# Branch stages of a two-block transformer kernel: half the silu columns and all gate columns by seven block products for eight

**Trace summary.** The page is one execution under the profiler, slowest core; times in us unless marked ns, Lnnn a source line. Parts: engine busy times, 40 slices in busy tenths (PEclk is TensorE's granted clock), DMA queues, the critical chain, the costliest instruction groups (busy, mean ns, idle before and its releaser), DMA issues. The chain is left out here.

```text
span 3261.7 us, 43914 instructions
## 1 busy us (share of the span) xinstructions
PE 3018.8 (93%) x16017; PEld 2468.3 (76%) x16017; DVE 2053.0 (63%) x3748; ACT 1407.3 (43%) x2790; POOL 1151.4 (35%) x1293
## 2 busy tenths in 40 slices
PE   6999989989999899798999999998889888999998
PEld 5678867756887667687887887788877788788787
DVE  6889976676998756676773014677857787301244
ACT  3357557224664662335663211455434543321232
POOL 2226532232463224421004242245443355524331
PEclk8999999999999999899999999998999999999999
DMA  8412333541233344410002114123241232412342
GB/s 294 136 56 88 113 107 115 168 161 39 72 97 115 101 153 148 131 39 1 1 11 94 44 60 145 34 58 91 68 124 47 58 99 78 156 49 101 116 155 71
DMA packets 229609, 309.41 MB, mean 95 GB/s; under 512 B 41199, under 2 KB 142447, under 8 KB 227217
## 3 DMA queue, kind: packets, MB, share of 16 engines
q1 hardware_dynamic: 216722, 281.43, 27.9%
q10 hardware_dynamic: 12672, 25.17, 2.1%
HBM read 244.01 MB, written 62.52 MB: 94 GB/s over the span
## 5 line engine op out<-in xcount | busy, mean ns | idle before, releaser
L1017 PE MATMUL psum<-qs,hT 128*128 128x512 f32 x1248 | 284.5, 390 | 2.1 <-POOL qs L1102 2.1
L1017 PEld LDWEIGHTS psum<-qs,hT 128*128 128x128 f32 x1248 | 233.8, 188 | 52.6 <-POOL qs L1102 4.2
L2769 PE MATMUL psum<-bhsa,bringa 128*128 128x512 f32 x1056 | 241.7, 391 | 2.7 <-POOL bringa L2830 2.7
L2769 PE MATMUL psum<-bhsn,bringn 128*128 128x512 f32 x1056 | 241.1, 390 | 2.4 <-DVE bhsn L2851 1.5
L2769 PEld LDWEIGHTS psum<-bhsa,bringa 128*128 128x128 f32 x1056 | 199.2, 189 | 44.7 <-issue 3.1
L2769 PEld LDWEIGHTS psum<-bhsn,bringn 128*128 128x128 f32 x1056 | 197.9, 188 | 45.0 <-DVE bmixn L2891 2.2
L3148 PE MATMUL psum<-hTs,cws 128*128 128x512 f32 x960 | 230.2, 396 | 0.0
L3148 PEld LDWEIGHTS psum<-hTs,cws 128*128 128x128 f32 x960 | 179.3, 190 | 36.3
L1182 DVE TENSOR_SCALAR_CACHE_REDUCE junk<-score,cand 128x384 uint8<-128x384 f32 x248 | 186.8, 810 | 2.2
L1897 PE MATMUL psum<-w_out,oys 128*128 128x512 f32 x768 | 180.4, 397 | 6.8 <-POOL oys L1964 4.5
L1897 PEld LDWEIGHTS psum<-w_out,oys 128*128 128x128 f32 x768 | 146.6, 192 | 40.7 <-POOL oys L1964 5.8
(11 more groups left out here) (563 smaller groups left out, 7164.4 us busy)
## 6 DMA issues: line engine op xcount, KB each, us to landing
stg<-in_w_in SPq DMA_DIRECT2D x88, 256.0 KB, 2.7
score<-in_w_ada SPq DMA_DIRECT2D x32, 512.0 KB, 3.9
pj<-ptmp ACTq DMA_DIRECT2D x64, 256.0 KB, 2.1
dlb<-blocks SPq DMA_DIRECT2D x32, 512.0 KB
dlb<-in_w_in SPq DMA_DIRECT2D x20, 512.0 KB, 3.8
wa<-in_w_ada SPq DMA_DIRECT2D x8, 1024.0 KB, 12.2
ostg<-in_w_out SPq DMA_DIRECT2D x16, 512.0 KB, 6.0
x<-ozb SPq DMA_DIRECT2D x16, 512.0 KB, 3.0
```

The lines of the kernel that those rows point to most:

```text
L1017: mm = pe.matmul(bank(m), lhs, rhs, start=(first and x == 0), stop=(last and x == 2))
L2769: mm = pe.matmul(ps[:, m, :], w[:, a, fs], h, start=(j == 0 and x == 0), stop=(j == KC - 1 and x == 2))
```

**Timings so far.**

| What | Value |
|---|---|
| Median of 3 runs | 3271.2 us (3266.68 to 3271.27) |
| The profiled execution's own time | 3263.46 us |
| Its span in the profile | 3261.7 us |
| PE busy | 3018.8 us, 93% of the span |
| VectorE, ScalarE, GpSimd busy | 63%, 43%, 35% |
| Mean granted TensorE clock | 0.971 |

**Computes.**

```python
h = rms_norm(x, norm_pre[i])
(aq, ak, av, az, dq, dk, dv, db, da, dz, gate_att, gate_dn) = split_cols(h @ w_in[i])
...
y_att = (o_att * jax.nn.silu(az)) @ w_br_att[i]
...
y_dn = (o_dn * jax.nn.silu(dz)) @ w_br_dn[i]
mix = (jax.nn.sigmoid(gate_att) * y_att + jax.nn.sigmoid(gate_dn) * y_dn) @ w_out[i]
```

**Patch.** The first silu pass and the two branch passes stay as they were. The other silu pass and both gate passes become six pairs of 256 columns. For each pair the 1024 inner rows, the 256 columns and the 1024 tokens are halved, and the 2x2 block product is made of seven products of 12 matmuls each, 84 in place of 96. The seven use sums of weight blocks (made by VectorE in `S`, four additions a pair) and sums of blocks of h (made once a stage by `make_t`, four times: four VectorE subtractions in place, three high parts on ScalarE, three low parts on VectorE). Four chunks of h are loaded a second time for that, and the raw chunks lie in a ring of four. The sums of the products are taken on VectorE and ScalarE in eight tiles. Since T13 takes the place of `mixT`, the gates are stored to DRAM (`gated`) and loaded as one transfer of 4 MB when the last pair's products are done, ahead of the fourth slice of the first branch pass in the order of issue.

```diff
+    HK, PROD, PAIRS = KC // 2, 7, 6
+    RING, STAGING, LEAD, TMP, U, HST = 4, 3, 2, 2, 8, 4
+    chunks = []
+    for kc in range(LOADED, KC):
+        chunks += [(kc, False)] + ([(kc - HK, True)] if kc >= HK else [])
...
+            def load_chunk(i):
+                kc, again = chunks[i]
+                if i >= HST:
+                    past, second = chunks[i - HST]
+                    if past < HK and not second:
+                        sp.wait_ge(s_hlo, past + 1 - DONE)
+                    else:
+                        sp.wait_ge(s_T, past % HK + 1)
+                sp.dma_start(hst[i % HST][:, :], t["hTd"][:, kc, :]).then_inc(s_h[i % HST], 16)
...
+                if n == BR0 + STAGING - 1:
+                    store_gates(4)
+                    store_gates(5)
+                    sp.wait_ge(s_prod, PROD * PAIRS)
+                    for q in range(2):
+                        sp.wait_ge(s_gst[q], 128)
+                    sp.dma_start(mixT[:, :, :], t["gated"]).then_inc(s_gl, 16)
...
+            def product(n):
+                ...
+                pe.wait_ge(s_lo, n + 1 - DONE)
+                if j == 0 and p == F_S2:
+                    pe.wait_ge(s_T, HK)
+                if opens and j < 2:
+                    pe.wait_ge(s_act, bank + 1)
+                ...
+                for kc in range(HK):
+                    for i, (a, b) in enumerate(((0, 0), (0, 1), (1, 0))):
+                        mm = pe.matmul(ps[:, bank, :], ring[:, n % RING, a, kc * P:(kc + 1) * P], moving(p, b, kc),
+                                       start=(opens and kc == 0 and i == 0), stop=(kc == HK - 1 and i == 2),
+                                       skip_group_check=True)
+                mm.then_inc(s_prod, 1)
...
+            def t_hi(i):
+                a, b = hst[chunk(i, True) % HST], hst[chunk(i + HK, False) % HST]
+                act.wait_ge(s_traw, i + 1)
+                wait_item(act, i)
+                act.activation(T13[:, 0, i, :], a[:, :], ACT.Copy)
+                act.activation(T4[:, 0, i, :], b[:, 0:HALF], ACT.Copy)
+                act.activation(hs[:, 0, i, HALF:SEQ], b[:, HALF:SEQ], ACT.Copy).then_inc(s_thi, 1)
...
+            SILU_AT = {KC + 2: (0, 1, 2, 3), KC + 3: (4, 5), KC + 5: (6, 7)}
+            for n in range(DONE, ITEMS):
+                hi(n)
+                if KC - 2 <= n < KC + 2:
+                    t_hi(n - KC + 2)
+                for m in SILU_AT.get(n, ()):
+                    silu(m)
+                if PAIR0 <= n - LEAD < BR0:
+                    after(n - LEAD)
...
+            def make_t(i):
+                a, b = wait_chunk(dve, i, True), wait_chunk(dve, i + HK)
+                dve.wait_ge(s_hlo, i + HK + 1 - DONE)
+                early, late = slice(0, HALF), slice(HALF, SEQ)
+                if i < DONE:
+                    dve.wait_ge(s_used, DONE)
+                    link(dve.tensor_copy(hs[:, 0, i, early], a[:, early]))
+                    link(dve.tensor_tensor(hs[:, 1, i, early], a[:, early], hs[:, 0, i, early].bitcast(F32), ALU.subtract))
+                link(dve.tensor_tensor(a[:, early], a[:, late], a[:, early], ALU.subtract))
+                link(dve.tensor_tensor(a[:, late], b[:, late], a[:, late], ALU.subtract))
+                link(dve.tensor_tensor(b[:, late], b[:, late], a[:, early], ALU.subtract))
+                dve.tensor_tensor(b[:, early], b[:, early], b[:, late], ALU.subtract).then_inc(s_traw, 1)
+                dve.wait_ge(s_thi, i + 1)
+                dve.tensor_tensor(T13[:, 1, i, :], a[:, :], T13[:, 0, i, :].bitcast(F32), ALU.subtract)
+                dve.tensor_tensor(T4[:, 1, i, :], b[:, early], T4[:, 0, i, :].bitcast(F32), ALU.subtract)
+                dve.tensor_tensor(hs[:, 1, i, late], b[:, late], hs[:, 0, i, late].bitcast(F32),
+                                  ALU.subtract).then_inc(s_T, 1)
...
+            for kc in range(DONE, HK + 2):
+                h_hi(kc)
+            make_t(0)
+            h_hi(HK + 2)
+            make_t(1)
+            weight_sums(0)
+            h_hi(HK + 3)
+            make_t(2)
+            make_t(3)
```

More of the change, by code:

```diff
@@ L2648, in stage_branch @@
     tag = "n" if mix_in is not None else "a"
[L2649 to L2653, removed]
+    HK, PROD, PAIRS = KC // 2, 7, 6
+    RING, STAGING, LEAD, TMP, U, HST = 4, 3, 2, 2, 8, 4
+    PAIR0, BR0 = KC, KC + PROD * PAIRS
+    ITEMS = BR0 + 2 * KC
+    DONE = 1
     LOADED = 2 if mix_in is not None else DONE
     mix_last = k.mix_last[0 if mix_in is None else 1]
+    F_A11, F_S2, F_S1, F_A12, F_S3, F_S4, F_A22 = range(PROD)
@@ L2659, in stage_branch @@
         ring = k.sb(ctx, f"bring{tag}", [P, RING, 2, HALF], F32R)
[L2660 to L2666, removed]
+        raw = [k.sb(ctx, f"braw{i}{tag}", [P, 2, HK, 2, P]) for i in range(2)]
@@ new lines, in stage_branch @@
+        S = [k.sb(ctx, f"bsum{i}{tag}", [P, HK, P]) for i in range(2)]
+        tmp = [k.sb(ctx, f"btmp{tag}{i}", [P, HALF]) for i in range(TMP)]
+        if ahead:
+            park = nc.sbuf_top
+        else:
+            park = nc.sbuf_base
+            k.sb(ctx, "bpark", [P, 2 * KC * HALF])
+        T4 = nc.alloc_sbuf_tensor_at(f"bt4{tag}", [P, 2, HK, HALF], F32R, offset=park)
+        hst = [nc.alloc_sbuf_tensor_at(f"bhst{tag}{i}", [P, SEQ], F32, offset=park + 16 * SEQ + 4 * SEQ * i) for i in range(HST)]
@@ L2667, in stage_branch @@
+        tile = [[nc.alloc_sbuf_tensor_at(f"btile{tag}{q}{i}", [P, HALF], F32, offset=park + 16 * SEQ + 8 * SEQ * q + 2 * SEQ * i)
+                 for i in range(4)] for q in range(2)]
         s_w = [k.sem(f"w_loaded{i}") for i in range(STAGING)]
-        s_h = [k.sem(f"hT_loaded{i}") for i in range(2)]
+        s_k = [k.sem(f"pair_loaded{i}") for i in range(2)]
+        s_h = [k.sem(f"hT_loaded{i}") for i in range(HST)]
         s_y = [k.sem(f"y_loaded{i}") for i in range(2)]
@@ L2673, in stage_branch @@
         s_chi, s_clo = k.sem("conv_hi_ahead"), k.sem("conv_lo_ahead")
+        s_traw, s_thi, s_T, s_S, s_prod, s_kept, s_u, s_out, s_gl, s_ch = (k.sem(n) for n in (
+            "T_raw", "T_hi", "T_lo", "weight_sums", "product", "first_and_fifth_kept", "sums_of_products", "pair_activated",
+            "gates_loaded", "dve_chain"))
+        s_gst = [k.sem(f"gates_stored{i}") for i in range(2)]
         block = ctx.enter_context(nc.Block())
-        def loads(n, ring):
-            return 16 * (n // ring + 1 - (1 if n % ring < LOADED else 0))
@@ L2679, in chunk_in, with pair_of @@
[L2679 to L2693, removed]
-            else:
-                eng.wait_ge(s_mm, U * (c + 1))
+        def pair_of(n):
+            return divmod(n - PAIR0, PROD)
@@ new lines, in item, with pass_of, wait_item @@
+        def item(j, p):
+            return PAIR0 + PROD * j + p
+        def pass_of(n):
+            return (0, n) if n < PAIR0 else (1 + (n - BR0) // KC, (n - BR0) % KC)
+        def wait_item(eng, n):
+            if PAIR0 <= n < BR0:
+                eng.wait_ge(s_prod, n - PAIR0 + 1)
+            else:
+                c, kc = pass_of(n)
+                if kc < KC - 1:
+                    eng.wait_ge(s_used, c * (KC - 1) + kc + 1)
+                else:
+                    eng.wait_ge(s_mm, U * (c + 1))
@@ new lines, in stage_slot, with pair_raw, source @@
+        def stage_slot(n):
+            area = raw[0] if n < PAIR0 else raw[1]
+            q = staged.index(n) % STAGING
+            return area[:, :, :, :, :].rearrange("p a k f q -> p (a k f q)")[:, q * HALF:(q + 1) * HALF]
+        def pair_raw(j):
+            return raw[(j + 1) % 2]
+        def source(n):
+            if DONE <= n < LOADED:
+                return first.w1_in[:, :]
+            if not PAIR0 <= n < BR0:
+                return stage_slot(n)
+            j, p = pair_of(n)
+            r = pair_raw(j)
+            return {F_A11: r[:, 0, :, 0, :], F_S2: S[1][:, :, :], F_S1: S[0][:, :, :], F_A12: r[:, 1, :, 0, :],
+                    F_S3: r[:, 0, :, 1, :], F_S4: S[1][:, :, :], F_A22: r[:, 1, :, 1, :]}[p]
@@ new lines, in chunk, with wait_chunk, columns_of, home @@
+        def chunk(kc, again):
+            return chunks.index((kc, again))
+        def wait_chunk(eng, kc, again=False):
+            i = chunk(kc, again)
+            eng.wait_ge(s_h[i % HST], 16 * (i // HST + 1))
+            return hst[i % HST]
+        def columns_of(j):
+            c, g = divmod(j, 2)
+            off = (silu_off + HALF, gate_off, gate_off + HALF)[c]
+            return off + 2 * P * g
+        def home(j, i):
+            c, g = divmod(j, 2)
+            f, half = ((0, 0), (1, 1), (0, 1), (1, 0))[i]
+            return (4, 0, 4)[c] + 2 * g + f, half
@@ L2697, in _, with wait_tiles @@
+        def wait_tiles(eng, j):
+            if j in (2, 3):
+                eng.wait_ge(s_sm, U + 4 * (j - 2) + 4)
+            elif j >= 4:
+                eng.wait_ge(s_gst[j % 2], 64)
         @block.sync
@@ L2700, in _, with load_slice @@
             wbr = w_branch[0].rearrange("(k p) n -> p k n", p=P)
```

(194 more changed lines are left out.)

134 lines of the change are left out of this document (95 added, 39 removed).

**Outcome.** Run time went up by 0.95%.

The changed kernel takes 3300.06 us (median; 3294.83 to 3305.16) beside 3268.97 us of the kernel before: ratio 1.0095, interval 1.0075 to 1.0115, 31 us slower.

A forecast was written before the change was run, and what follows sets the result against it. TensorE was taken to set the pace in both branch stages. Per stage -16.4 + 16 + 4 + 1, about +5; two stages +10, with the delta stage's branch-value loads +12: 3283 us, range 3264 to 3300.

The forecast's parts named there:

- 72 matmuls less: In each branch stage, TensorE runs 72 fewer matmuls, saving 16.4 us, at most 33 us in all.
- held up until the first pair starts: At each stage's start, pieces 6 and 7 wait for chunks, then the pairs wait: about 16 us lost a stage.
- waits inside the pairs: High part of the next pair's first block follows two activations in ScalarE's order: 1 us a stage allowed.
- waits at the branch passes: Fourth slice, queued behind the gates' 12.2 us transfer, is ready near 21 us; three pieces cover 16.4: about 4 us.
- the price of the chain: At the stage's start, four make_t and two loads with casts: 9.5 + 4.7 + 8 + 4.7 + 8 + 8 = 43 us.
- four chained subtractions of 0.69 us: VectorE's part of one make_t; with high and low parts some 8 us, the first 9.5.
- the prediction had 1758 us: Time put for the first make_t in the attention stage, with the chain ending near 1801 us.
- one short product would run while the chain ended: After the first pass, through at 1782.5 us without the chain, TensorE would have one short product left to run.
- the loads of chunks 6 and 7 add 4.7 us each to the chain: Each load waits for a make_t (first, second), then costs 3.6 us to land and a cast of 1.1 us.
- the traffic of 4 MB of branch values: Delta stage loads these among the chunks: a little more time, taking the two stages' sum from +10 to +12.

**Why the prediction had the direction right and the size wrong.**

The prediction put the changed kernel at 3283 us, 12 us slower; it took 3300.1 us, 31 us slower.

Main cause: the sums of blocks of h that the seven products need are made by one serial chain of VectorE and ScalarE at the start of each branch stage, and TensorE waits for it, three times in the attention stage for 18.4 us and three times in the delta stage for 22.9 us. With the sums left out, and with them the second loads and the waits of the loads, the T blocks filled with copies and all else kept, the program took 3246.2 us in place of 3300.1, that is 23 us less than before the change: the seven products are worth their price, the chain in front of them is not.

The account, in us. A matmul is 2.72 / 12 = 0.2267 apart from the next; the waits are the rows of TensorE's waits, after less before; the slow running is what groups of matmuls took beyond the same count at full clock (5.6 for 24). Pieces 6 and 7 are the last two of the stage's first pass; each waits for a chunk of h whose load waits for a part of the chain:

| Term | forecast, each stage | attention | delta |
|---|---|---|---|
| 72 matmuls less | -16.4 | -16.3 | -16.3 |
| held up until the first pair starts: three waits | +16, and +2 in the delta stage | +18.4 | +22.9 |
| and slow matmuls in pieces 6 and 7, between these waits | none of its own | +4.0 | +4.3 |
| slow matmuls in the first pair, behind the last of them | none | +1.8 | +2.0 |
| waits inside the pairs | +1 | 0 | 0 |
| waits at the branch passes | +4 | +2.2 | +3.7 |
| slow matmuls behind the wait at the branch pass | none | 0 | +1.8 |
| sum | about +5 and +7 | +10.1 | +18.4 |
| measured | | +10.8 | +20.3 |

- That the change takes 72 matmuls a stage off the path was right to 0.1 us.
- That the chain of make_t would cost all that was saved was right in its mechanism. The step that failed is the price of the chain, and it is the biggest miss: until the first pair started the stages lost 22.4 and 27.2 us where 16 and 18 were forecast, 15.6 of the 19 us by which +12 fell short of +31. The prediction gave the chain 43 us: make_t of 9.5, 8, 8 and 8 us, and two loads with a cast at 4.7 us each. In the attention stage it took 51.6 us (1762.9 to 1814.5 us): make_t of 11.7, 10.4, 12.4 and 8.5 us, and 4.3 us for each load and cast. Within it, "four chained subtractions of 0.69 us" is what was wrong: that price was read where GpSimd was idle. Nine instructions of this chain ran beside GpSimd's splits and took 1.6 to 2.8 us; their excess over 0.69 us adds up to 12 us (an estimate from their durations), more than the 8.6 us by which the chain was longer than forecast, while the four subtractions of the last make_t, with GpSimd idle, took 0.68 to 0.69 us. When the loads were moved, the slow subtractions moved with the splits. No run took the splits away.
- The chain began a little sooner than forecast: the prediction had 1758 us where the stage starts at 1735.6, 22.4 us in; it was 20.5 us in (1762.9 - 1742.4). This hid 1.9 us of the miss.
- That one short product would run while the chain ended was wrong. The first product of the first pair reads no T block, but it needs a PSUM bank that the first silu reads, and ScalarE's order puts that silu behind the high parts of the last T block. So the first product started at 1813.59 us, 1 us before the last T block was ready (1814.55), and 1.8 of the 2.7 us that a product takes at full clock were not hidden (an estimate; no run moved the silu).
- That the loads of chunks 6 and 7 add 4.7 us each to the chain was right as a price, but freeing them gains little. With these loads no longer waiting for make_t, the kernel took 3294.8 us and the stages were 0.9 and 2.6 us shorter: two waits went, but the first pair then waited 20.4 us in one piece in the attention stage. The last T block was ready 4.9 and 5.6 us earlier, and more than half of that was lost to a wait that the edit put on the first silu. The larger part of the chain is VectorE's work and its round trips to ScalarE.
- The delta stage lost more (27.2 us until the first pair, for 22.4), and the 2 us that the prediction allowed there for the traffic of 4 MB of branch values missed why. The last T block was ready about as late, 70.4 us after the stage's first matmul for 72.1 in the attention stage, but in the kernel before TensorE was through the first pass after 41.4 us in the delta stage and 48.3 us in the attention stage: there is less other work to cover the chain. With pair weights and branch values loaded behind the chunks, the program took 3298.6 us, no change that can be told.
- The prediction had no term for TensorE's clock. After most of the waits TensorE was granted half its clock for some of the next piece: 24 matmuls took 7.05 to 8.32 us in place of 5.60, and single ones up to 765 ns in place of 389. This comes to about 14 us in the two stages, but 8.3 us of it lie in pieces 6 and 7, ahead of another wait for the chain, and made that wait shorter. With the loads in another order piece 6 ran in 5.72 us for 7.05, and the wait behind it was 9.04 us for 7.70. Only the slow matmuls with no such wait behind them lengthen the stage: 1.8 us in the attention stage, 3.8 us in the delta stage. In the Trainium skill, "TensorE: Matmul & The Clock Gate", the section "Loop structure matters more than you think" says that a long DMA wait between matmuls drops the clock and the matmul behind it runs cold. This trace agrees for waits on operands that VectorE and GpSimd made, with a granted clock of 0.50 in the 3.4 us behind the third wait of the attention stage and 1.00 in 95 us of products that follow; the piece that took 5.72 us came after a wait of 3.6 us all the same.
- The round trip of the gates cost less than forecast: 2.2 us a stage for 4. The transfer took the 12.2 us that were forecast. The other 1.5 us in the delta stage are waits for VectorE, which reads the banks of the first branch pass. Together with the 1 us a stage inside the pairs that did not come, these allowances were too large and made the total miss smaller; that is luck.
- The rest, 0.7 and 1.9 us, is not assigned.

That the waits come from the sums and the loads tied to them is shown by the run without the sums. That GpSimd's splits make the chain longer is read from which instructions overlap, in two kernels; what the stage would take without them was not measured.

**What to carry to other kernels.**

An algebraic saving on the bottleneck engine needs operands that did not exist before: ask when the last of them is ready and how long the bottleneck has other work, before counting the saved products. Price a chain of elementwise work by rows taken where the neighbouring engines are as busy as they will be. Add the slow matmuls behind the last wait that the change creates on TensorE; those ahead of a further wait for the same chain only shorten that wait. Work that is meant to cover a wait must not itself stand behind the chain, as the first silu did here in ScalarE's order. Freeing the loads of a chain gains little when its arithmetic is most of it.

**What the runs showed of the hardware that was not expected.**

A VectorE subtraction of two SBUF operands of 128x512 float32 took 0.68 to 0.69 us alone, and 1.63 to 2.87 us where a GpSimd subtraction had begun before it; where GpSimd's began after it (1778.88 and 1779.05 us in the kernel after) it kept its 0.68 us. GpSimd's own subtraction of 128x1024 went from 2.39 to 2.73 us and its 128x512 from 1.29 to 1.7 us. The Trainium skill, "GPSIMD Engine Reference", section "1. Specifications", names the shared SBUF interfaces and contention with VectorE instructions that have two SBUF inputs; the trace agrees, and the slowdown here is up to fourfold for VectorE. Casts with one input suffered too: 0.69 us alone, up to 2.57 us beside GpSimd in the kernel after.
